# Gate tiles one pair ahead, and the B and C products between half units, in the Mamba-2 part of a two-layer decoder step

## The chip, the cores and the metric

The kernel is one program on one core of a Trainium2 chip. The metric is device time in microseconds (us), from one launch of the whole program. Three runs of the kernel before gave 2372.0, 2373.55 and 2376.2 us; the median is 2373.55.

Five engines work side by side, each with its own instruction queue: TensorE (PE, matrix products into PSUM banks), VectorE (DVE), ScalarE (ACT), GpSimd (POOL) and SyncE (SP, which here only starts the weight loads). They meet at counters (semaphores): an instruction waits until a counter has reached a value, and everything behind it on the same engine waits with it.

## The reference, cut to what matters

One step of a hybrid decoder for 512 prompt tokens and 64 sample tokens (8 sequences of 8), 576 columns in all. Layer 0 is half a SwiGLU, a Mamba-2 mixer and half a SwiGLU; layer 1 has sliding-window attention in the mixer's place. The change is in the mixer alone:

```python
proj = h @ w_in
z, xbc, dt_raw = proj[..., :D_INNER], proj[..., D_INNER:D_INNER + CONV_DIM], proj[..., D_INNER + CONV_DIM:]
xc = silu(conv_b + sum(xin[:, k:k + L] * conv_w[k] for k in range(4)))     # gives x, B and C
dt = softplus(dt_raw + dt_bias);  acs = cumsum(dt * a)                     # within chunks of 128
y_diag = einsum(C B^T * decay, x * dt);  states = einsum(B, decay_to_end, x * dt)
y_off = einsum(C, h_in, exp(acs))
y = (y_diag + y_off + d_skip * x) * silu(z)
y = rmsnorm over each of 4 groups of y, times gate_norm
out = y @ w_out
```

All is float32. A projection is made as three products of two-part operands (high and low part), so each weight tile has to be split before use.

## The kernel before

**Units.** Weights come in units of 1024 by 128, half a megabyte each, one output tile of 128 features each. SP loads a unit into `wraw`; ACT writes its high part to `whi` (`split_hi`, L974, once the unit two before has been multiplied); DVE writes the low part to `wlo` (`split_lo`, L1413); PE then runs 48 products of 288 columns (L494 for a whole unit, L531 where `half_unit` does it in two halves of 24). There are two slots, so a unit is split while the one before it is multiplied. `units_done` counts finished units, and `evicted` counts output tiles that have been taken out of PSUM.

**Stages of the mixer.** `b_and_c` multiplies the unit of dt, then 8 units of B and C (c = 0 to 3 are B's groups, c = 4 to 7 are C's). Behind each unit DVE and ACT take the tile out (`conv_in`, L1647 to L1651), run the convolution (L1133, L1662), a tanh (L1122) and the product that ends it (`conv_out`, L1668, L1670). The softplus of dt is spread over ACT and DVE in two parts; DVE's second part (L1717 to L1722) is queued after its work for c = 5, and L1722 raises `dt_dve` to 7. Then comes `heads`, in PE's order:

- unit x0, then `turn_dt` (dt transposed, L688, L689), then `b_c_products`: for each of 4 groups B transposed (L676, L677) and C B^T (L680, L682); behind group 0's the running sums of dt (`cumulate`, L695 to L699). ACT copies B and the sums out (`keep_b`, `keep_cumulated`), DVE masks C B^T (`mask_cb`, L1734, L1737).
- 16 bodies, p = 0 to 15, each for one pair of heads. For p below 15 PE does: first half of unit x(p+1), `turn_x(p)` (x transposed, L710, L711), second half, `states(p)` (L723, L728), first half of unit z(p), `turn_states(p)` (L736), second half, `outputs(p)` (L746 to L763). Body 15 has no x; z15's halves stand before and after `states(15)`.
- In bodies 5, 9 and 13 PE also sums the squares of a finished group (`group_sum`, L810, L811), and ACT turns the sum into 1/rms with two table loads in bodies 4, 8 and 12 (`group_rstd`, L1260, L1263).

**DVE's order in body p:** `conv_in` of x(p+1), `split_lo`, the chain of states (L1772, L1775), the product of the decays and the mask (L1805), the convolution of x(p+1), the sample states (L1811), `conv_out` of x(p+1), **the eviction of z(p) (L1821)**, then `gated(p)`: L1781 to L1784 out of PSUM, L1789, **the gate's own product (L1791)**, which waits for ACT's tanh of z(p) (L1231), and L1795; then `weighted(p+1)` (L1752 to L1764, which makes `xdd`, read by `states(p+1)`), and `split_lo` of the next unit but one.

**POOL in body p:** it scales the sample states (L2053), loads rows of sums (L2044), stores states (L2065, L2066), waits for z(p)'s eviction, adds body p-1's squares (L2083), in bodies 5 to 14 multiplies one finished tile by its group's 1/rms (L2072, two tiles in body 15), and starts the loads of the next states (L2017, L2020). In three bodies it also spreads B over sequences (L2089).

After the scan `mixer_out` multiplies by w_out: for each tile ACT writes `yhi`, DVE `ylo` (L1863), and PE's first product waits for `ylo`.

Of the kernel before, what the change touches and what calls it, by code (L numbers as in the profile page):

```python
# [17 lines left out]
ALU = mybir.AluOpType  # L18
# [117 lines left out]
def build(nc, w, x_in, params, consts, att_consts, dt_params, conv_state, ssm_state, ssm_state_t, cache_kt, cache_v,  # L136
          cache_kv, y_out, ssm_p_out, ssm_s_out, conv_p_out, conv_s_out, kwin_p_out, vwin_p_out, kv_kept_out,
          kv_new_out, cum_rows):
    with ExitStack() as ctx:
# [341 lines left out]
        def _(pe):  # L481
# [179 lines left out]
            def b_c_products():  # L661

                pe.wait_ge(rstd_ready, NORM["dt"] + 1)
                for g in range(GROUPS):
                    b = 2 + 3 * (g % 2)
                    pe.wait_ge(conv_done, 2 * (GROUPS + g) + 2)
                    if g == 0:
                        pe.wait_ge(evicted, TILE["xz"] + 3)
                    if g == 1:
                        cumulate()  # L670
                        pe.wait_ge(cum_kept, 5)
                    if g >= 2:
                        pe.wait_ge(b_kept, 2 * g - 2)
                        pe.wait_ge(cb_kept, 2 * g - 2)
                    for c in range(NC):
                        pe.transpose(bank[b][:, c * L:(c + 1) * L], BT[:, g, c * L:(c + 1) * L], ident)  # L676
                    pe.transpose(bank[b + 1][0:S, 0:P], BT[:, g, SEQ:T], ident).then_inc(b_turned, 1)  # L677
                    for c in range(NC):
                        cols = slice(c * L, (c + 1) * L)
                        pe.matmul(bank[b + 2][:, cols], BT[:, g, cols], CT[:, g, cols], start=True, stop=True)  # L680
                    pe.wait_ge(b_kept, 2 * g + 2)
                    pe.matmul(bank[b + 1][0:S, P:P + S], BT[:, g, SEQ:T], CT[:, g, SEQ:T], start=True,  # L682
                              stop=True).then_inc(cb_done, 1)

            def turn_dt():
                pe.wait_ge(dt_dve, 7)
                for c in range(NC):
                    pe.transpose(bank[7][:, c * 64:(c + 1) * 64], dtp[:, c * L:(c + 1) * L], ident[0:64, 0:64])  # L688
                pe.transpose(bank[7][0:S, 256:320], dtp[:, SEQ:T], ident[0:64, 0:64]).then_inc(dt_turned, 1)  # L689

            def cumulate():

                pe.wait_ge(dt_kept, 2)
                for c in range(NC):
# [7 lines left out]
            def turn_x(p, first):  # L702

                pe.wait_ge(conv_done, 2 * (2 * GROUPS + p) + 2)
                if not first:
                    pe.wait_ge(hT_ready, p)
                if not first:
# [58 lines left out]
            def heads():  # L766
                n, m = PLAN["xz"], TILE["xz"]

                def body(p, g, first=False, more=True, stats=None):


                    if more:
                        pe.wait_ge(evicted, m + 2 * p + 3)
                        half_unit(n + 1, 2 * p, 0, 0)
# [3 lines left out]
                    if first:  # L778
                        half_unit(n + 1, 0, 0, 1)
# [186 lines left out]
        def _(act):  # L966
# [157 lines left out]
            def b_and_c():  # L1124
# [3 lines left out]
                for c in range(2 * GROUPS):  # L1128
# [6 lines left out]
                    split_hi(n + c + 2, 0)  # L1135
                    if c:
                        act.wait_ge(conv_done, 2 * c)
                    conv_act(c, acc_c)
                    if c in (0, 3):
# [18 lines left out]
            def keep_b():  # L1158
                for g in range(GROUPS):
                    b = 2 + 3 * (g % 2)  # L1160
                    if g == 1:
                        keep_cumulated()
                    act.wait_ge(b_turned, g + 1)
                    act.activation(Btm[:, g, 0:NC, :], bank[b][:, :].rearrange("p (c n) -> p c n", c=NC),
                                   ACT.Copy).then_inc(b_kept, 1)
                    act.activation(Btm[0:S, g, NC, :], bank[b + 1][0:S, 0:P], ACT.Copy).then_inc(b_kept, 1)
# [43 lines left out]
            def heads():  # L1210
                n = PLAN["xz"]

                def body(p, first=False, more=True, stats=None):
                    if more:
                        past_rows(p + 1, p + 1 + 2 * GROUPS)
                        split_hi(n + 3, 2 * p)
                        conv_tap(p + 1, p + 1 + 2 * GROUPS, TILE["xz"] + 2 * p + 1)
# [6 lines left out]
                    if more:  # L1224
                        if not first:
                            act.wait_ge(z_ready, p)
# [1057 lines left out]
```

## Time and profile before

| | us |
|---|---|
| median of three runs | 2373.55 |
| the profiled execution's own time | 2373.24 |
| its span, first to last instruction | 2371.4 |
| busy in the span: PE, DVE, ACT, POOL | 2289.3, 1674.5, 1039.2, 354.9 |
| mean granted TensorE clock, of full speed | 0.984 |

The page has one line per group of instructions with busy time and idle time before it, the chain of work that ended last, and the span in 40 slices. The timeline has one line per instruction (equal ones in a row are merged): start, length, engine, line of the kernel, operation, what it writes from what, and in brackets how long the engine was idle before it and what released it. Lengths overlap their neighbours by some 0.1 us, so an instruction's cost in a row of others is read from start to start. The mixer lies between 410 and 860 us of the span.

### The profile page before, as it was taken

How to read it: one execution, taken by the hardware profiler on the slowest of the kernel's cores; microseconds unless marked ns; L12 is line 12 of the kernel's file. 1: busy time of each engine (PE TensorE's matmuls, PEld its weight loads, DVE VectorE, ACT ScalarE, POOL GpSimd, SP SyncE). 2: the span in 40 equal slices, each digit the busy share in tenths (PEclk: the TensorE clock that was granted, in tenths of full speed). 3: DMA queues.
4: the chain of work that ended last, by engine and by line, in shares of the span. 5: the costliest groups of instructions: out<-in, count | busy, mean ns of one | idle time of the engine just before them, and what ended most of it. 6: DMA issues, size and time to landing. Idle time of an engine off the chain costs nothing.

```text
span 2371.4 us, 45875 instructions
## 1 busy us (share of the span) xinstructions
PE 2289.3 (97%) x17251; PEld 2226.9 (94%) x17251; DVE 1674.5 (71%) x2615; ACT 1039.2 (44%) x1804; POOL 354.9 (15%) x312
## 2 busy tenths in 40 slices
PE   8999999989999899999999999999998899999997
PEld 8999999988888799999999999999997799999997
DVE  7999933668889844999952489996246459999622
ACT  5444522445666633444432344444236424444412
POOL 0000011214455422000012100000123240000011
PEclk9999999999999999999999999999999899999998
DMA  3222222335455422222222312222231012222222
GB/s 135 89 88 89 88 91 89 128 101 163 158 168 170 135 89 98 80 88 88 89 90 88 105 64 99 88 89 88 89 122 40 24 60 90 99 88 88 88 90 75
DMA packets 63653, 230.57 MB, mean 97 GB/s; under 512 B 7392, under 2 KB 7520, under 8 KB 63392
## 3 DMA queue, kind: packets, MB, share of 16 engines
q1 hardware_dynamic: 52560, 187.72, 23.0%
q0 software_dynamic: 10704, 41.10, 5.6%
q8 instruction: 67, 1.10, 0.2%
q10 hardware_dynamic: 288, 0.37, 0.0%
q14 instruction: 34, 0.28, 0.0%
HBM read 216.57 MB, written 14.56 MB: 97 GB/s over the span
## 4 chain that ended last, share of the span: by engine, by line
PE 79%; DVE 8%; issue 6%; ACT 4%; POOL 1%; DMA 1%; DVEq 0%; POOLq 0%; ACTq 0%; SPq 0%
PE psum L494 36%; PE psum L568 30%; PE psum L531 8%; ACT hhi L1010 1%; PE psum L728 1%; POOL probs L2135 1%; PE psum L723 1%; DVE part L1483 1%; DVE hloB L1478 1%; DVE cacc L1662 1%; DVE opraw_own L1445 1%; PE psum L922 1%; ACT th L1122 1%; DVE wlo L1413 1%; DVE wlo L1455 0%
## 5 line engine op out<-in xcount | busy, mean ns | idle before, releaser
L1413 DVE TENSOR_TENSOR wlo<-wraw,whi 128x1024 fp32r<-128x1024 f32 x197 | 270.0, 1371 | 323.1 <-ACT whi L974 318.6
L974 ACT ACTIVATE whi<-wraw 128x1024 fp32r<-128x1024 f32 x189 | 199.9, 1057 | 584.1 <-PE psum L494 557.5
L568 PE MATMUL psum<-Blo,whi 128*128 128x288 f32 x1216 | 363.0, 299 | 0.0
L568 PE MATMUL psum<-Bhi,wlo 128*128 128x288 f32 x1216 | 360.8, 297 | 0.0
L568 PE MATMUL psum<-Bhi,whi 128*128 128x288 f32 x1216 | 359.1, 295 | 0.0
L494 PE MATMUL psum<-hhi,whi 128*128 128x288 f32 x1408 | 304.0, 297 | 1.5 <-issue 1.3
L494 PE MATMUL psum<-hhi,wlo 128*128 128x288 f32 x1408 | 302.8, 296 | 0.0
L568 PE MATMUL psum<-Bhi,ophi_own 128*128 128x288 f32 x912 | 271.5, 298 | 13.4 <-DVE part L1483 7.7
L568 PE MATMUL psum<-Blo,ophi_own 128*128 128x288 f32 x912 | 269.2, 295 | 0.0
L568 PE MATMUL psum<-Bhi,oplo_own 128*128 128x288 f32 x912 | 268.5, 294 | 0.0
L568 PEld LDWEIGHTS psum<-Bhi,whi 128*128 128x128 f32 x1216 | 229.8, 189 | 0.0
L494 PEld LDWEIGHTS psum<-hhi,whi 128*128 128x128 f32 x1408 | 225.7, 189 | 3.6 <-issue 2.1
L568 PEld LDWEIGHTS psum<-Blo,whi 128*128 128x128 f32 x1216 | 228.7, 188 | 0.0
L568 PEld LDWEIGHTS psum<-Bhi,wlo 128*128 128x128 f32 x1216 | 228.6, 188 | 0.0
L494 PEld LDWEIGHTS psum<-hhi,wlo 128*128 128x128 f32 x1408 | 225.9, 189 | 0.0
L494 PE MATMUL psum<-hloB,whi 128*128 128x288 f32 x1024 | 220.3, 296 | 0.0
L568 PEld LDWEIGHTS psum<-Bhi,ophi_own 128*128 128x128 f32 x912 | 171.0, 188 | 17.0 <-DVE part L1483 8.2
L2006 POOL TENSOR_TENSOR sqsum<-x 128x576 f32<-128x576 f32 x6 | 6.9, 1145 | 1195.7 <-DVE x L1624 1138.4
L1483 DVE TENSOR_TENSOR part<-psum,part 128x288 f32<-128x288 f32 x380 | 172.5, 454 | 5.2
L1003 ACT ACTIVATE ophi_own<-opraw_own 128x512 fp32r<-128x512 f32 x152 | 96.2, 633 | 181.1 <-DVE opraw_own L1445 181.1
L568 PEld LDWEIGHTS psum<-Bhi,oplo_own 128*128 128x128 f32 x912 | 171.7, 188 | 0.0
L568 PEld LDWEIGHTS psum<-Blo,ophi_own 128*128 128x128 f32 x912 | 171.4, 188 | 0.0
(312 smaller groups left out, 5085.6 us busy)
## 6 DMA issues: line engine op xcount, KB each, us to landing
wraw<-w SPq DMA_DIRECT2D x349, 512.0 KB, 3.4
A<-cum_rows POOLq DMA_DIRECT2D x16, 576.0 KB, 4.0
h0s<-ssm_state POOLq DMA_DIRECT2D x16, 512.0 KB, 4.9
h0T<-ssm_state_t POOLq DMA_DIRECT2D x16, 512.0 KB, 5.2
ssm_s<-h0s POOLq DMA_DIRECT2D x16, 512.0 KB, 3.8
x<-x_in SPq DMA_DIRECT2D x8, 288.0 KB, 7.2
y<-ybuf SPq DMA_DIRECT2D x8, 288.0 KB, 2.7
kv_kept<-cache_kv POOLq DMA_DIRECT2D x1, 1920.0 KB, 8.9
```

Source lines behind the costliest of these rows:

```text
L494: last = pe.matmul(acc[:, 2 * pair + half, 0:HALF], wt[s][:, k * P:(k + 1) * P], m(k0 + k)[:, half * HALF:(half + 1) * HALF], start=start ...
L531: last = pe.matmul(acc[:, 2 * pair + half, 0:HALF], wt[s][:, k * P:(k + 1) * P], m[:, k, half * HALF:(half + 1) * HALF], start=k == 0 and ...
L568: last = pe.matmul(of_p[p], wt[:, cols], m[:, p, k, :], start=k == 0 and i == 0, stop=k == NK // 2 - 1 and i == 2)
L723: last = pe.matmul(bank[2][:, c * P:(c + 1) * P], xdd[:, c, :], Btm[:, g, c, :], start=True, stop=True)
L728: last = pe.matmul(bank[3 + b][:, :], xdd[seqs, NC, :], Bm[seqs], start=True, stop=True)
L922: last = pe.matmul(acc[:, 2 * d + half, 0:HALF], wt[s][:, k * P:(k + 1) * P], src[:, k, half * HALF:(half + 1) * HALF], start=k == 0 and i ...
L974: act.activation(whi[n % 2][:], wraw[RAW[n]][:], ACT.Copy).then_inc(weights_hi, 1)
L1003: act.activation(hi, raw, ACT.Copy).then_inc(op_hi, 1)
L1010: act.activation(hhi[:, i, :], hid(i), ACT.Copy).then_inc(h_hi, 1)
L1122: act.activation(th[:, 0:CLEN], cacc[:, 0:CLEN], ACT.Tanh).then_inc(conv_tanh, 1)
L1413: dve.tensor_tensor(wlo[n % 2][:], wraw[RAW[n]][:], whi[n % 2][:].bitcast(F32), ALU.subtract).then_inc(weights_lo, 1)
L1483: dve.tensor_tensor(out, of_p[p], other, ALU.add).then_inc(part_ready, 1)
```

## The change

What it does:

- **Gate one pair ahead.** The units come as x0, z0, x1, z1, up to x15, z15. Body p multiplies x(p+1) and z(p+1), and body 15 multiplies nothing. DVE evicts z(p+1) where it evicted z(p), and runs the gate's product for p+1 (`gate`) directly behind that, ahead of `gated(p)`, out of which it is taken. z0 has its eviction and gate before body 0.
- **dt.** `turn_dt` stands between the halves of the unit c = 6, in bank 4; `keep_dt` is DVE's first work for c = 6. `cumulate` stands between the units c = 7 and x0.
- **B and C products.** One group each between the halves of c = 7, x0 and z0, and one behind z0, all in banks 4 to 7. `keep_b`, `keep_cumulated` and `mask_cb` are spread likewise over ACT and DVE.
- **POOL** stores the sums before it waits for the last C, and takes `keep_rows(0)` after the first load of rows; in a body it waits for z(p+1)'s eviction.
- ACT's and DVE's last split of the scan now belongs to w_out's second unit, whose split in `mixer_out` goes.

```diff
 def b_and_c():                                  # PE
-                    unit(PLAN["bc"] + c, 0, NK, (c + 1) % 2, tiles_of(xhi), tiles_of(xlo), 0, True, True)
+                    half_unit(PLAN["bc"] + c, 0, (c + 1) % 2, 0)
+                    if c == 6:
+                        turn_dt()
+                    if c == 7:
+                        b_c_product(0)
+                    half_unit(PLAN["bc"] + c, 0, (c + 1) % 2, 1)
...
             def turn_dt():
                 pe.wait_ge(dt_dve, 7)
+                pe.wait_ge(rstd_ready, NORM["dt"] + 1)
...
 body(p) of heads()                              # PE
                     if more:
-                        pe.wait_ge(evicted, m + 2 * p + 3)
-                        half_unit(n + 1, 2 * p, 0, 0)
+                        pe.wait_ge(evicted, m + 2 * p + 4)
+                        half_unit(n + 2, 2 * p, 0, 0)
...
                     turn_x(p, first)
-                    if more and not first:
-                        half_unit(n + 1, 2 * p, 0, 1)
-                    if not more:
-                        pe.wait_ge(evicted, m + 2 * p + 3)
-                        half_unit(n + 1, 2 * p, 0, 0)
+                    if more:
+                        half_unit(n + 2, 2 * p, 0, 1)
                     states(p, g)
                     if more:
-                        pe.wait_ge(evicted, m + 2 * p + 4)
-                        half_unit(n + 2, 2 * p, 0, 0)
-                        turn_states(p)
-                        half_unit(n + 2, 2 * p, 0, 1)
-                    else:
-                        half_unit(n + 1, 2 * p, 0, 1)
-                        turn_states(p)
+                        pe.wait_ge(evicted, m + 2 * p + 5)
+                        half_unit(n + 3, 2 * p, 0, 0)
+                    turn_states(p)
+                    if more:
+                        half_unit(n + 3, 2 * p, 0, 1)
                     outputs(p, g)
...
+                cumulate()
                 pe.wait_ge(evicted, m)
                 half_unit(n, 0, 1, 0)
+                b_c_product(1)
                 half_unit(n, 0, 1, 1)
-                turn_dt()
-                b_c_products()
+                pe.wait_ge(evicted, m + 1)
+                half_unit(n + 1, 0, 0, 0)
+                b_c_product(2)
+                half_unit(n + 1, 0, 0, 1)
+                b_c_product(3)
...
 b_and_c()                                       # DVE
+                    if c == 6:
+                        keep_dt()
+                    if c == 7:
+                        mask_cb(0)
                     dve.wait_ge(units_done, n + c + 1)
...
 gated(p)                                        # DVE
-                    dve.wait_ge(z_tanh, p + 1)
-                    dve.scalar_tensor_tensor(yall[:, p, :], th[:, 0:T], 1.0, yall[:, p, :], ALU.add,
-                                             ALU.mult).then_inc(z_ready, 1)
...
 body(p)                                         # DVE
-                    dve.wait_ge(units_done, n + 2 * p + (3 if more else 2))
-                    if p >= 3:
-                        dve.wait_ge(gsum_step, p - 2)
-                    dve.scalar_tensor_tensor(halves(yall[:, p, :]), out_of(0), 0.5, halves(rstd[:]), ALU.mult,
-                                             ALU.mult).then_inc(evicted, 1)
+                        evict_z(j)
+                        gate(j)
                     gated(p)
```

## Rows read from the trace of the kernel before

**Rows 1.** The page: busy time, and the chain that ended last.
```profile
PE 2289.3 (97%) x17251; PEld 2226.9 (94%) x17251; DVE 1674.5 (71%) x2615; ACT 1039.2 (44%) x1804; POOL 354.9 (15%) x312
PE 79%; DVE 8%; issue 6%; ACT 4%; POOL 1%; DMA 1%; DVEq 0%; POOLq 0%; ACTq 0%; SPq 0%
```

**Rows 2.** Timeline, 468 to 496 us: units c = 6 on, with dt's last softplus step.
```profile
468.62 0.50 PE L494 MATMUL psum<-xhi,whi 128*128 128x288 f32 x2 [1.43 <-DVE wlo L1413]
476.26 0.51 DVE L1722 TENSOR_SCALAR dtp<-dtp,dtprm 32x576 f32<-32x576 f32 x1
482.69 0.50 PE L531 MATMUL psum<-xhi,whi 128*128 128x288 f32 x2 [1.05 <-DVE wlo L1413]
490.47 0.63 PE L676 MATMUL psum<-cst,BT 128*128 128x128 f32 x4 [0.71 <-DVE cbuf L1651]
495.46 0.66 PE L676 MATMUL psum<-cst,BT 128*128 128x128 f32 x4 [1.10 <-ACT dend L1175]
```

**Rows 3.** Timeline, PE: the first states, and the first product of w_out.
```profile
512.17 2.08 PE L723 MATMUL psum<-Btm,xdd 128*128 128x128 f32 x8 [3.92 <-DVE xdd L1764]
826.77 0.82 PE L494 MATMUL psum<-yhi,whi 128*128 128x288 f32 x2 [6.28 <-DVE ylo L1863]
```

**Rows 4.** Windows after both: length, busy by engine (count), granted clock, DMA.
```profile
512.17:521.30 9.13, 9.12 (x33) 7.40 (x34) 8.91 (x13) 6.99 (x15) 3.46 (x4) 0.50 0.41 148
826.77:831.90 5.13, 5.13 (x21) 5.13 (x22) 5.13 (x6) 5.13 (x8) 3.02 (x4) 0.51 0.18 68
```

**Rows 5.** Timeline: body 5 from z5's eviction to the states of body 6.
```profile
625.64 0.75 DVE L1821 SCALAR_TENSOR_TENSOR yall<-psum,rstd 128x576 f32<-128x576 f32 x1
626.48 1.43 POOL L2083 TENSOR_TENSOR gsum<-gsum,yall 128x576 f32<-128x576 f32 x1 [0.84 <-DVE yall L1821]
627.87 1.79 POOL L2072 TENSOR_TENSOR yall<-yall,gsum 128x576 f32<-128x576 f32 x1
628.31 1.98 DVE L1791 SCALAR_TENSOR_TENSOR yall<-th,yall 128x576 f32<-128x576 f32 x1
632.86 1.21 DVE L1413 TENSOR_TENSOR wlo<-wraw,whi 128x1024 fp32r<-128x1024 f32 x1
633.48 1.05 PE L723 MATMUL psum<-Btm,xdd 128*128 128x128 f32 x8
```

**Rows 6.** Timeline: the same stretch one body later.
```profile
644.99 0.75 DVE L1821 SCALAR_TENSOR_TENSOR yall<-psum,rstd 128x576 f32<-128x576 f32 x1
645.77 0.69 ACT L1231 ACTIVATE th<-yall 128x576 f32<-128x576 f32 x1 [0.72 <-DVE yall L1821]
646.59 1.45 POOL L2083 TENSOR_TENSOR gsum<-gsum,yall 128x576 f32<-128x576 f32 x1
647.09 2.81 DVE L1789 TENSOR_TENSOR sqsum<-sqsum,yo 128x448 f32<-128x448 f32 x1
647.98 1.43 POOL L2072 TENSOR_TENSOR yall<-yall,gsum 128x576 f32<-128x576 f32 x1
653.27 1.16 PE L723 MATMUL psum<-Btm,xdd 128*128 128x128 f32 x8 [0.31 <-DVE xdd L1764]
```

**Rows 7.** Timeline: other DVE products that start while POOL is in a product.
```profile
707.34 2.14 DVE L1789 TENSOR_TENSOR sqsum<-sqsum,yo 128x448 f32<-128x448 f32 x1
707.54 1.44 POOL L2072 TENSOR_TENSOR yall<-yall,gsum 128x576 f32<-128x576 f32 x1
821.12 2.75 POOL L2072 TENSOR_TENSOR yall<-yall,gsum 128x576 f32<-128x576 f32 x2
821.98 2.38 DVE L1789 TENSOR_TENSOR sqsum<-sqsum,yo 128x448 f32<-128x448 f32 x1
```

**Rows 8.** Timeline: body 8, whose ACT work ends in the group's 1/rms.
```profile
690.09 0.69 ACT L1256 ACTIVATE yall<-yall 128x576 f32<-128x576 f32 x1 [4.11 <-DVE yall L1795]
696.59 1.22 DVE L1413 TENSOR_TENSOR wlo<-wraw,whi 128x1024 fp32r<-128x1024 f32 x1 [2.11 <-ACT whi L974]
```

**Rows 9.** Timeline: z14's eviction, and the states of body 15.
```profile
804.04 0.75 DVE L1821 SCALAR_TENSOR_TENSOR yall<-psum,rstd 128x576 f32<-128x576 f32 x1
811.40 1.16 PE L723 MATMUL psum<-Btm,xdd 128*128 128x128 f32 x8 [1.21 <-DVE xdd L1764]
```

More of the change, by code:

```diff
@@ new lines, in b_and_c, with b_c_product @@
+                    half_unit(PLAN["bc"] + c, 0, (c + 1) % 2, 0)
[4 more added lines that the diff above has]
+                    half_unit(PLAN["bc"] + c, 0, (c + 1) % 2, 1)
+            def b_c_product(g):
+                pe.wait_ge(conv_done, 2 * (GROUPS + g) + 2)
+                if g == 1:
+                    pe.wait_ge(cum_kept, 5)
+                if g:
+                    pe.wait_ge(b_kept, 2 * g)
+                    pe.wait_ge(cb_kept, 2 * g)
+                for c in range(NC):
+                    pe.transpose(bank[5][:, c * L:(c + 1) * L], BT[:, g, c * L:(c + 1) * L], ident)
+                pe.transpose(bank[6][0:S, 0:P], BT[:, g, SEQ:T], ident).then_inc(b_turned, 1)
+                for c in range(NC):
+                    cols = slice(c * L, (c + 1) * L)
+                    pe.matmul(bank[7][:, cols], BT[:, g, cols], CT[:, g, cols], start=True, stop=True)
+                pe.wait_ge(dt_kept, 2)
+                pe.matmul(bank[4][0:S, 0:S], BT[:, g, SEQ:T], CT[:, g, SEQ:T], start=True, stop=True).then_inc(cb_done, 1)
@@ L704, in turn_x @@
                 pe.wait_ge(conv_done, 2 * (2 * GROUPS + p) + 2)
-                if not first:
+                if first:
+                    pe.wait_ge(b_kept, 2 * GROUPS)
+                    pe.wait_ge(cb_kept, 2 * GROUPS)
+                else:
                     pe.wait_ge(hT_ready, p)
-                if not first:
                     pe.wait_ge(y_step, 5 * p - 2)
@@ L1156, in softplus, with keep_b @@
                     act.activation(r[:], ln[:], ACT.Exp, scale=-1.0).then_inc(dt_act, 1)
[L1158 to L1166, printed above, removed]
+            def keep_b(g):
+                act.wait_ge(b_turned, g + 1)
+                act.activation(Btm[:, g, 0:NC, :], bank[5][:, :].rearrange("p (c n) -> p c n", c=NC),
+                               ACT.Copy).then_inc(b_kept, 1)
+                act.activation(Btm[0:S, g, NC, :], bank[6][0:S, 0:P], ACT.Copy).then_inc(b_kept, 1)
             def keep_cumulated():
@@ L1224, in body @@
                     if more:
-                        if not first:
-                            act.wait_ge(z_ready, p)
+                        act.wait_ge(z_ready, p + 1)
                         conv_act(p + 1 + 2 * GROUPS)
-                    split_hi(n + 4 if more else n + 3, 2 * p)
-                    act.wait_ge(evicted, TILE["xz"] + 2 * p + (5 if more else 4))
-                    act.wait_ge(conv_done, 2 * ((p + 1 if more else p) + 2 * GROUPS) + 2)
-                    act.activation(th[:, 0:T], yall[:, p, :], ACT.Tanh).then_inc(z_tanh, 1)
-                    if more:
+                        split_hi(n + 5, 2 * p)
+                        gate(p + 1)
                         square(p)
@@ L1236, in body, with gate @@
                         group_rstd(stats, 3)
+                def gate(p):
+                    act.wait_ge(evicted, TILE["xz"] + 2 * p + 4)
+                    act.wait_ge(conv_done, 2 * (p + 2 * GROUPS) + 2)
+                    act.activation(th[:, 0:T], yall[:, p, :], ACT.Tanh).then_inc(z_tanh, 1)
                 def skip(p):
@@ L1242, in skip @@
                     act.activation(yd[:], xs[:], ACT.Copy, scale=column(G_D, p)).then_inc(skip_ready, 1)
+                keep_b(1)
                 split_hi(n + 2, 0)
-                keep_b()
+                keep_b(2)
+                exponentials(0)
                 conv_act(2 * GROUPS)
-                exponentials(0)
+                keep_b(3)
+                split_hi(n + 3, 0)
+                gate(0)
                 skip(0)
@@ L1789, in gated, with evict_z, gate @@
                     dve.tensor_tensor(yd[:, L:T], yd[:, L:T], yo[:, L:T], ALU.add).then_inc(y_step, 1)
+                    dve.wait_ge(y_step, 5 * p + 4)
+                    dve.wait_ge(z_ready, p + 1)
+                    dve.tensor_tensor(yall[:, p, :], yd[:], yall[:, p, :], ALU.mult).then_inc(y_step, 1)
+                def evict_z(p):
+                    dve.wait_ge(units_done, n + 2 * p + 2)
+                    if p >= 3:
+                        dve.wait_ge(gsum_step, p - 2)
+                    dve.scalar_tensor_tensor(halves(yall[:, p, :]), out_of(0), 0.5, halves(rstd[:]), ALU.mult,
+                                             ALU.mult).then_inc(evicted, 1)
+                def gate(p):
                     dve.wait_ge(z_tanh, p + 1)
@@ L2066, in body @@
                     pool.dma_start(ssm_s_out[:, p, :, :].rearrange("b q n -> q b n"), h0s[:]).then_inc(hs_stored, 16)
-                    pool.wait_ge(evicted, m + 2 * p + (5 if more else 4))
+                    if more:
+                        pool.wait_ge(evicted, m + 2 * p + 6)
                     if p:
@@ L2215 @@
         gate_up_units(I["ffn1_w_gu"][0]), units(I["ffn1_w_down"][0]),
[L2216 removed]
+        units(wdt), units(wbc), np.stack([ux, uz], 1).reshape(-1, P, UNIT * P), w_out,
         gate_up_units(I["ffn2_w_gu"][0]), units(I["ffn2_w_down"][0]), units(I["w_kv"]),
```

90 lines of the change are left out of this document (33 added, 57 removed).

## The prediction

> **What bounds the kernel now.** I read the page first: PE is busy for 97% of the span and carries 79% of the chain that ended last [rows 1]. The change neither adds nor takes away a product, so it can only move the time in which PE waits or runs at the lower clock. I went through PE's timeline over the mixer for such places, and then through DVE, ACT and POOL around each. Four kinds are there. Around the products of B and C PE waits 1.05, 0.71 and 1.10 us [rows 2]. Before the first states it waits 3.92 us for `xdd`, and the clock that is granted then is 0.50 for 9.13 us (1.2 instead of 2.4 GHz) [rows 3, 4]. In the bodies it hardly waits, but it is a close thing: from z5's eviction to z6's is 19.35 us (644.99 less 625.64), and `xdd` is there 7.22 us after the eviction, where PE takes up the states at 7.84 us [rows 5]; a body later DVE is late and PE waits 0.31 us [rows 6]. Last, behind the scan PE waits 6.28 us [rows 3]. So DVE's path from the eviction to `xdd` has 0.6 us to spare in each body. That is the number to keep in mind.
>
> **Up to the eviction in body 0.** Everything before DVE's second softplus step stands as it was, so its times can be taken over. The unit c = 6 starts at 468.62. Two units and the 1.05 us wait fill the time to 482.69, which makes 6.5 us a unit and 3.25 us a half [rows 2]. PE reaches `turn_dt` at 471.9. It waits there for `dt_dve` 7, and L1722, which raises it, ends at 476.77 [rows 2]. **PE stands for 4.9 us in the middle of a unit.** Behind it are queued the second half, the unit c = 7 and all else; DVE, which has `keep_dt` ahead of c = 6's eviction, and ACT follow from there. Before, `turn_dt` came two units later and found dt ready.
>
> The clock: after 3.92 us of waiting it was at half for 9.13 us, in which eight products took 2.08 us against 1.05 us at full clock [rows 3 to 5], so some 4.3 us were lost. After 6.28 us it was at half for 5.13 us, 2.3 us lost [rows 3, 4]. After the 1.43 us at 468.62 the pair of products takes 0.50 us and nothing is lost [rows 2]. A wait of 4.9 us followed by ordinary half units is nearest to the second; I take 2.3, with 0 and 4.3 as ends.
>
> What goes: I walked PE's new order with the durations of before. Each product of B and C has a half unit (3.25 us) between it and the next, and the copy and the mask it waits for take about 0.9 us each, so the 0.71 and 1.10 go. The 1.05 (a split behind the softplus) goes, since DVE catches up during the stall. The 3.92 goes too: `exponentials(0)` no longer waits behind four copies, x1's second half covers `weighted(0)`, and `xdd` is ready about 0.8 us before PE wants it. With it goes its low clock, 4.3. That is 6.8 + 4.3 = 11.1 us. By the eviction in body 0 PE has also done one unit more (z1), 6.5 us. So this eviction comes 4.9 + 2.3 + 6.5 - 11.1 = 2.6, with rounding **2.7 us later**; ends 0.4 and 4.7. POOL's `keep_rows(0)` behind the loads and its earlier store of the sums end well before body 0 needs them: nothing. SP loads the same units two ahead: nothing. ACT's and DVE's spread copies are the same instructions, covered by half units: nothing, and up to 1 us if that cover is gone.
>
> **In the bodies.** Let T be the start of z's eviction. PE's order is the same, with z(p+1) for z(p). DVE's is not: the gate's product now stands directly behind the eviction. It waits for ACT's tanh, which starts at T + 0.78 and takes 0.69 [rows 6], so the gate starts at T + 1.6, after about 0.8 us in which DVE has nothing it may do. POOL started L2083 at T + 0.84 and goes on with L2072, in all till T + 3.65 at 1.43 each [rows 5, 6]. The gate reads two tiles of SBUF. What happens to such a product when POOL is in one is in the trace: L1791 took 1.98 us, ending as L2072 does plus its own run [rows 5], where it has 0.75 us elsewhere. Does it get in between POOL's two? L1789 started at 647.09 inside L2083 and ended at 649.90, behind L2072 (649.41) [rows 6]. So did the one at 707.34, and the one at 821.98, which sat out two of L2072 [rows 7]. Three of three are **held through both**.
>
> So in bodies 5 to 14 the gate ends at T + 3.65 + 0.6 = 4.25 (0.49 us ran after release for 448 columns [rows 6], 0.6 for 576). L1781 to L1784 follow: 1.44 us (L1789 starts 2.10 after L1821 [rows 6], less 0.66 for the eviction), to 5.69. L1789, free now, takes 0.64, to 6.33. L1795 and `weighted` take 2.57 (from L1791's end at 630.29 to 632.86 [rows 5]), to T + 8.9, and PE starts 0.13 later, at T + 9.0 in place of 7.84. **PE waits 1.2 us more in such a body.** Nothing gives it back: the evictions and splits behind it shift alike, and the next eviction hangs on PE's `outputs`.
>
> The sum, interval by interval from z(p)'s place to the next. After 5, 6, 7, 9, 10, 11 and 13: 7 x 1.2 = 8.4. In two of these POOL's L2089 catches L1789 as well, 0.45 each: 0.9. What before already loses to late DVE work in three of them (0.31 at 653.27 [rows 6] and the like) is inside the 1.2: less 1.2. After 8 and 12, PE has the group's sum first and arrives at 9.1, so `xdd` costs nothing; but ACT's square waits for L1795, which ends 1.5 us later than now, and ACT is the late one there: it starts the square at 690.09 and lets DVE's split wait 2.11 us [rows 8]. Chain, `turn_states` and PE follow: 2 x 1.4 = 2.8. After 4, the same with 1.1 us to spare: 0.4. Bodies 0 to 3 have only L2083 or nothing; the gate is free at T + 2.85 and `xdd` at T + 7.5, inside 7.84: 0. Together 8.4 + 0.9 - 1.2 + 2.8 + 0.4 = **11.3 us**; ends -1.2 (not held, below) and 20 (below).
>
> **Behind z14's place.** Before, `xdd` for body 15 was there at T + 7.2 and the states at T + 7.36, with z15's halves around [rows 9]. Now it is there at T + 8.9, nothing stands between, and POOL's last three products and DVE's behind them hang on it as before: 1.7 later. The gate is no longer there after L1789: 0.85 less. The unit z15 (6.5 us) is off PE but was never what w_out's first product waited for, so its absence gives nothing here; it was counted above where it went. PE's own waits (about 5 us, then 2.7) will bring the low clock to `states` and `outputs`. From 3.2 us, `outputs` may become 6, still about as late as POOL. I take +0.8 us; ends -1 and 2.5. The split taken out of `mixer_out` is made in body 14 instead, in covered time: nothing.
>
> **Sum:** 2.7 + 11.3 + 0.8 = 14.8 us on the execution of 2373.24 us, which is 0.3 under the median of the runs. I predict **2388 us**, and for this case alone 2382 to 2394.
>
> **Rivals.**
> (1) *DVE gets in between POOL's two products.* Then the gate ends at T + 2.85 in every body, as in bodies 1 to 4, `xdd` at T + 7.5, inside PE's 7.84. The loop then costs nothing and loses the 1.2 us of late DVE work: -1.2, with +0.4 for ACT's later square; the tail is about -0.5. Sum 2.7 - 0.8 - 0.5 = 1.4: **2374.6 us**, not slower by what counts. It decides for this side if a waiting DVE product starts before POOL's next; against it stand rows 6 and 7, for it only that no gate has yet stood there. The Trainium skill ("SBUF — State Buffer", Who interferes with whom) says that whichever of a DVE product with two SBUF inputs and a GpSimd product issues first has the shared port pair for the whole instruction while the other blocks. The rows agree on the blocking. Taken literally, first come first served would give the port to DVE after L2083, which is this rival's time; the three held products speak against that reading.
> (2) *The clock falls in the bodies too.* A wait of 1.2 us stands beside the states, of which half are small. If half clock follows, each fall costs some 2.3 us [rows 4]. For four bodies that is 9 us: **2397 us**. Against it: a wait of 1.43 us brought none [rows 2], nor did 1.21 us before the states of body 15 [rows 9].
> (3) *Faster.* The gate is not held, the clock does not fall after the stall (-2.3), and the last body shortens PE's wait by the whole 1 us. Sum 0.4 - 1.2 - 1 = -1.8: 2371.5 us. To be faster by more than 0.2% it would need 3 us more, for which I find no place; the 4.9 us stall is fixed by counters.
>
> **Chances.** Forecast 0.62, (1) 0.2, (2) 0.1, (3) and unseen gains 0.08. The range leaves out most of (2)'s upper part and the gains: 2371.5 to 2394. A measurement here can tell about 0.2% (4.7 us) from no change. Slower by more than that, over 2378.3: 0.72. Within: 0.21. Faster: 0.07.
>
> **What would show it.** In the profile after, PE waits near 472 for DVE's L1722 (some 5 us), with a clock of 0.50 behind; no wait of 3.92 before the first states; from body 5 on the gate's product lasts about 2.6 us and L1789 0.64; `states` start at T + 9.0 with a wait named `xdd` in seven bodies. If the gate lasts 1.2 us in those bodies, (1) is right and the loop term falls. The prediction is wrong altogether if PE doesn't stop at `turn_dt`.

## The result, and the profile after

The changed kernel takes 2381.02 us (median of 8 runs, 2379.5 to 2384.72), the kernel before 2373.24 in the runs beside it. The ratio is 1.0033, with a 95% interval of 1.0022 to 1.0044. So it is **7.8 us slower**. I had predicted 14.8 us more, 2388.0 us. The measured time lies inside the whole range, 2371.5 to 2394, and 1 us below the narrower one for the forecast's own case, 2382 to 2394.

The profiled execution's span is 2378.2 us against 2371.4: 6.8 us more. I cut both traces at the same events, and the difference falls into four parts; behind them it is -0.2 us. T is the start of the eviction in a body, as in the prediction (z(p) before, z(p+1) after).

| stretch | before | after | difference | predicted |
|---|---|---|---|---|
| start of the unit c = 6 | 468.62 | 466.91 | -1.7 | 0 |
| from there to T of body 0 | 59.27 | 60.78 | **+1.5** | +2.7 |
| T of body 0 to T of body 14 | 276.15 | 283.99 | **+7.8** | +11.3 |
| from there to w_out's first product | 22.73 | 22.05 | **-0.7** | +0.8, with what follows |

The -1.7 is nothing that the change was made for. Before, PE waited 2.12 us for `wlo` until 446.30, and the clock was 0.76 over the next 6.70 us; after, it waited 2.48 us until 445.75, and the clock stayed at 1.00 (windows below, the changed kernel's first: 48 products in 6.70 us against 39). The prediction's list of waits lacks this one. Over all the kernels of this document it falls out either way: after this wait, of 1.65 to 2.62 us, six of thirteen traces show 0.75 or 0.76, seven show 1.00. So some 1.5 us of any difference between two single traces can come from here.

```profile
445.75:452.45 6.70, 6.62 (x48) 6.38 (x48) 6.29 (x13) 2.50 (x3) 0.74 (x2) 1.00 0.24 81
446.30:453.00 6.70, 6.70 (x39) 6.70 (x40) 6.30 (x13) 2.51 (x3) 0.74 (x2) 0.76 0.24 81
```

The page: busy time, and the chain that ended last (answers rows 1). PE's own part of the chain fell from 79% to 73%, DVE's rose from 8% to 11%.

```profile
PE 2292.1 (96%) x17251; PEld 2227.6 (94%) x17251; DVE 1672.7 (70%) x2615; ACT 1038.6 (44%) x1804; POOL 356.0 (15%) x312
PE 73%; DVE 11%; issue 9%; ACT 5%; POOL 1%; DVEq 0%; DMA 0%; POOLq 0%; ACTq 0%
```

Four of PE's waits in the mixer by what ended them: total us, times, longest.

```profile
PE psum L713 <- DVE yo L1791: 8.7, 5, 3.7
PE psum L687 <- DVE dtp L1732: 4.8, 1, 4.8
PE psum L494 <- DVE ylo L1877: 4.1, 1, 4.1
PE psum L726 <- DVE xdd L1771: 2.9, 2, 2.4
```

The line numbers have moved. L687 is `turn_dt`, L713 `turn_x`, L726 the first of the states. On DVE the eviction is L1805, the gate L1810, the products out of PSUM L1788 to L1791, the product with D's part L1796 (L1789 before), y's last L1799. POOL's sum of squares is L2098, its product by 1/rms L2087. The longest list is not the one I had named: PE waits for `yo` at `turn_x`, not for `xdd` at the states.

**At `turn_dt`** (timeline, answers rows 2): PE stands 4.80 us for dt. Then the window from there to 480.30 (length, busy by engine, granted clock, DMA) has a clock of 0.67: half speed up to about 478.6, full speed from 479.2. Before the first states nothing waits now, and the window that was at 0.50 in rows 4 is at 1.00.

```profile
475.13 0.46 PE L687 MATMUL psum<-cst,dtp 64*128 64x64 f32 x4 [4.80 <-DVE dtp L1732]
476.22 0.68 PE L531 MATMUL psum<-xlo,whi 128*128 128x288 f32 x2
516.18 1.05 PE L726 MATMUL psum<-Btm,xdd 128*128 128x128 f32 x8
```
```profile
475.13:480.30 5.17, 5.17 (x29) 5.08 (x30) 0.55 (x2) 0.00 (x0) 0.00 (x0) 0.67 0.02 6
512.17:521.30 9.13, 9.13 (x68) 8.25 (x67) 7.35 (x16) 5.38 (x15) 1.91 (x1) 1.00 0.30 98
```

**In body 5** (timeline; answers rows 5, T = 627.56): the gate asks at T + 1.50 and lasts 2.87 us, until both of POOL's products are over. `turn_x` then waits 1.59 us for L1791.

```profile
627.56 0.75 DVE L1805 SCALAR_TENSOR_TENSOR yall<-psum,rstd 128x576 f32<-128x576 f32 x1
628.48 1.45 POOL L2098 TENSOR_TENSOR gsum<-gsum,yall 128x576 f32<-128x576 f32 x1
629.06 2.87 DVE L1810 SCALAR_TENSOR_TENSOR yall<-th,yall 128x576 f32<-128x576 f32 x1 [0.75 <-ACT th L1238]
629.87 1.44 POOL L2087 TENSOR_TENSOR yall<-yall,gsum 128x576 f32<-128x576 f32 x1
633.40 0.63 PE L713 MATMUL psum<-cst,xs 128*128 128x128 f32 x4 [1.59 <-DVE yo L1791]
637.17 1.05 PE L726 MATMUL psum<-Btm,xdd 128*128 128x128 f32 x8
```

**In body 6** (timeline; answers rows 6, T = 648.68): the gate gets in between. It lasts 1.45 us, and it is POOL's second product that is stretched, from 1.44 to 1.97. `turn_x` waits 0.18 us.

```profile
649.56 1.45 POOL L2098 TENSOR_TENSOR gsum<-gsum,yall 128x576 f32<-128x576 f32 x1
650.19 1.45 DVE L1810 SCALAR_TENSOR_TENSOR yall<-th,yall 128x576 f32<-128x576 f32 x1 [0.75 <-ACT th L1238]
650.96 1.97 POOL L2087 TENSOR_TENSOR yall<-yall,gsum 128x576 f32<-128x576 f32 x1
653.11 0.63 PE L713 MATMUL psum<-cst,xs 128*128 128x128 f32 x4 [0.18 <-DVE yo L1791]
```

All fourteen intervals, from T of body p to T of the next:

| body | 0 | 1 | 2 | 3 | 4 | 5 | 6 | 7 | 8 | 9 | 10 | 11 | 12 | 13 |
|---|---|---|---|---|---|---|---|---|---|---|---|---|---|---|
| before | 19.35 | 19.35 | 19.33 | 19.34 | 20.38 | 19.35 | 19.91 | 19.61 | 20.72 | 19.34 | 19.35 | 19.76 | 21.02 | 19.34 |
| after | 19.35 | 19.63 | 19.63 | 20.41 | 20.85 | 21.12 | 19.71 | 19.85 | 20.85 | 21.14 | 19.63 | 19.82 | 20.87 | 21.13 |

Only bodies 5, 9 and 13 have the long gate (2.87, 2.87, 2.88 us), and these three carry 5.4 of the 7.8 us.

**Behind the scan** (timeline and window; answers rows 3 and 9): the two waits stand bare, what follows runs at half clock (0.50 over 10.46 us), and w_out's first product comes no later behind T than before.

```profile
816.00 0.63 PE L713 MATMUL psum<-cst,xs 128*128 128x128 f32 x4 [3.72 <-DVE yo L1791]
819.14 2.08 PE L726 MATMUL psum<-Btm,xdd 128*128 128x128 f32 x8 [2.40 <-DVE xdd L1771]
833.73 0.82 PE L494 MATMUL psum<-yhi,whi 128*128 128x288 f32 x2 [4.14 <-DVE ylo L1877]
```
```profile
819.14:829.60 10.46, 10.44 (x59) 6.90 (x59) 5.01 (x7) 0.88 (x2) 5.58 (x5) 0.50 0.51 167
```

### The profile page after: what moved, and what is told of

The parts are those of the page before. It is cut to its first block, busy times and chain, and to the rows that moved or that the text cites. A ratio compares the mean times of both kernels' runs of the same rounds, so it can differ in the third digit from the quotient of the medians.

```text
span 2378.2 us, 45881 instructions
## 1 busy us (share of the span) xinstructions
PE 2292.1 (96%) x17251; PEld 2227.6 (94%) x17251; DVE 1672.7 (70%) x2615; ACT 1038.6 (44%) x1804; POOL 356.0 (15%) x312
## 4 chain that ended last, share of the span: by engine, by line
PE 73%; DVE 11%; issue 9%; ACT 5%; POOL 1%; DVEq 0%; DMA 0%; POOLq 0%; ACTq 0%
PE psum L494 35%; PE psum L568 25%; PE psum L531 8%; DVE part L1489 1%; DVE wlo L1461 1%; DVE opraw_own L1451 1%; DVE opraw L1451 1%; ACT hhi L1011 1%; PE psum L731 1%; POOL probs L2150 1%; PE psum L726 1%; DVE hloB L1484 1%; PE psum L923 1%; DVE cacc L1668 1%; DVE wlo L1419 0%
```

## The experiments

The expectations number an interval by the tile evicted at its start, z(p+1): their interval 6 is body 5, 10 is body 9, 14 is body 13. (From T1 to T15, which the first calls fifteen intervals, there are fourteen.) Each kernel is the changed one with the edit shown. Ratios are to the kernel before, timed on the same chip (2373.6 us for the first four, 2374.5 for the next four, 2374.1 for the last three).

**The gate's place.** Two kernels move the gate's product on DVE: back to where it stood (behind L1796), or behind `weighted`.

```diff
 body(p), gated(p)                               # DVE
                         evict_z(j)
-                        gate(j)
...
                     dve.tensor_tensor(yd[:, L:T], yd[:, L:T], yo[:, L:T], ALU.add).then_inc(y_step, 1)
+                    if p < NX - 1:
+                        gate(p + 1)
```

> The changed kernel with one part undone: the gate's product of z(p+1) goes back into gated(p), between L1796 and L1799; z is still projected and evicted a pair ahead. Theory A (the loop loses 7.8 us of its 284.0 because the gate, placed behind the eviction, is held by POOL's products and pushes the last product out of PSUM past turn_x): the fifteen intervals from T1 to T15 fall to about 276, turn_x waits no more, and the time falls by about 7.5 us, to 2373.5. Rival B (the loop loses because z is a pair ahead, whatever the gate's place): the intervals stay near 284 and the time near 2381.

Measured 2372.48 us, ratio 0.9995 (0.9986 to 1.0004). The loop of fourteen intervals takes 275.49 us (after: 283.99).

```diff
 body(p)                                         # DVE
                         evict_z(j)
-                        gate(j)
...
                         weighted(j, False)
                         split_lo(n + 5, 2 * p)
+                        gate(j)
```

> The changed kernel with the gate's product of z(p+1) moved off DVE's path from the eviction to xdd: it stands behind weighted(p+1) and the split that follows. Theory A: as for the gate in gated, the loop falls to about 276 and, since xdd comes some 0.6 us earlier in every body, the 1.2 us of late DVE work that the kernel before had is gone too: about 275, and the time falls by 8 to 9.5 us, to 2372. Rival E (the gate is only late somewhere else: conv_in of the next x follows it and PE waits for that before the next half unit): the loop keeps 0.5 us or more a body, 7 us in all, and the time stays near 2380.

Measured 2370.92 us, ratio 0.9990 (0.9981 to 0.9999); the loop takes 274.69 us. The timeline of its body 5 has the gate at 0.74 us, and nothing in front of `turn_x`:

```profile
626.27 1.43 POOL L2098 TENSOR_TENSOR gsum<-gsum,yall 128x576 f32<-128x576 f32 x1 [0.48 <-DVE yall L1805]
627.67 1.80 POOL L2087 TENSOR_TENSOR yall<-yall,gsum 128x576 f32<-128x576 f32 x1
629.53 0.60 PE L713 MATMUL psum<-cst,xs 128*128 128x128 f32 x4
633.21 0.74 DVE L1810 SCALAR_TENSOR_TENSOR yall<-th,yall 128x576 f32<-128x576 f32 x1
```

The whole loop term hangs on this one instruction's place. Both kernels keep the stall at `turn_dt` (4.79 us), and still the first is level with the kernel before: so the rest of the change, stall included, costs nothing in sum.

**POOL's part in it.** One kernel lets POOL wait for the gate between its two products; one leaves the second product out of bodies 5 to 14, so that ten tiles are not multiplied by 1/rms.

```diff
 body(p)                                         # POOL
+                    if more and finish:
+                        pool.wait_ge(z_ready, p + 2)
                     for t in finish:
```

> The changed kernel, and POOL in bodies 5 to 14 waits for the gate's product (z_ready) between its two products L2098 and L2087. Theory A (in three intervals of 21.13 us the gate sits out both of POOL's products, and only there turn_x waits 1.6 us): the gate lasts 1.4 us in every one of them, the three intervals fall to about 19.7 each, and the time falls by about 4.4 us, to 2376.6; the other intervals stay. Rival D (these intervals are long because DVE and POOL come late out of the interval before, which has the group's sum): the three stay above 20.5 and the time within 1.5 us of the changed kernel's.

Measured 2376.92 us, ratio 1.0014 (1.0004 to 1.0023). Bodies 5, 9 and 13 fall from 21.1 to 19.8 us, 4.0 us in all, so theory A has these three right. It had the others unchanged, and they rise by 2.7 us together (body 6 to 20.71, since POOL ends later). The profiled execution, of 2380.95 us, was the slowest of its runs: the loop's gain in it, 1.4 us, is not that of the median.

```diff
 body(p)                                         # POOL
                     for t in finish:
                         pool.wait_ge(grstd, t // 4 + 1)
-                        pool.tensor_tensor(yall[:, t, :], yall[:, t, :], gsum[:, t // 4, :], ALU.mult).then_inc(yn_ready, 1)
+                        if more:
+                            pool.sem_inc(yn_ready, 1)
+                        else:
+                            pool.tensor_tensor(yall[:, t, :], yall[:, t, :], gsum[:, t // 4, :],
+                                               ALU.mult).then_inc(yn_ready, 1)
```

> The changed kernel; POOL's product of one finished tile by its group's 1/rms is left out of bodies 5 to 14 (a bare increment stands there, so those ten tiles are not multiplied by 1/rms; body 15 keeps its two). Theory (the gate is held behind POOL's second product in three intervals, which the transposes of x and the states then wait for, 1.5 to 1.8 us each): the gate takes 1.4 us in every interval from the second on, ending with POOL's sum of squares; the intervals 6, 10 and 14 fall from 21.13 to 19.6 us, and the interval 7 from 19.71 to 19.6. The group intervals 5, 9 and 13 stay at 20.85 and the loop loses 4.6 to 5.3 us: 2376 us. Rival (the gate's place itself costs, by the 0.75 us that DVE stands idle in front of it, whatever POOL does): the intervals 6, 10 and 14 keep 0.8 us or more above 19.6, and the time is 2378.5 us or more. Second rival (as predicted: both POOL products together set the whole 7.8 us): without the second product the others fall as well, to 19.35, and the time is 2373 us.

Measured 2378.15 us, ratio 1.0018 (1.0009 to 1.0027). Bodies 5, 9 and 13 go to 19.76, 19.77 and 19.77 us, as the theory said and against both rivals: the gate's place costs 0.3 to 0.4 us a body with one product beside it, 1.8 with a hold through two. The time is 2 us above the 2376 expected. Bodies 7 and 11 rose from 19.85 and 19.82 to 20.46 and 20.40, since POOL's spreading of B now comes earlier and stretches L1799 to 2.1 us in place of 1.5.

**POOL's products elsewhere.** Ahead of the stores, planned for 3.8 to 0.9 us before the eviction (in the trace they begin 3.4 to 6.1 us before it):

```diff
 body(p)                                         # POOL
                         keep_rows(p + 1, p + 1 + 2 * GROUPS, m + 2 * p + 2)
+                        products(p, finish)
                     pool.wait_ge(h_step, 4 * p + 4)
...
-                    if more:
-                        pool.wait_ge(evicted, m + 2 * p + 6)
-                    if p:
-                        add_square(p - 1)
-                    for t in finish:
...
```

> The changed kernel; in the bodies before the last POOL makes its two products ahead of its stores of the states, some 3.8 to 0.9 us before the eviction instead of 0.8 to 4.2 us behind it. All the work is kept. Theory (what the loop loses is the gate's waiting for POOL, and nothing else): the gate takes 0.75 us in all intervals, and the loop goes back to some 276 us from 284: 2373.5 us. Rival (the collision only moves: the convolution's products on DVE, which read two tiles of SBUF, are then held for 1.4 to 2.9 us where DVE has 1.2 us of idle time to give, so the eviction comes later by 0.2 to 1.7 us in each of 13 intervals): 2381 us or more.

Measured 2383.11 us, ratio 1.0035 (1.0023 to 1.0046): the rival. The gate takes 0.76 us everywhere, but the collision has moved. In body 7 the three taps of the convolution take 5.29 us instead of 2.60, the eviction is late, and PE waits 2.55 us for it (timeline):

```profile
661.03 5.29 DVE L1668 SCALAR_TENSOR_TENSOR cacc<-cbuf,prm,cacc 128x600 f32<-128x600 f32 x3
662.02 1.40 POOL L2101 TENSOR_TENSOR gsum<-gsum,yall 128x576 f32<-128x576 f32 x1
663.40 1.39 POOL L2095 TENSOR_TENSOR yall<-yall,gsum 128x576 f32<-128x576 f32 x1
668.91 0.63 PE L531 MATMUL psum<-xhi,whi 128*128 128x288 f32 x2 [2.55 <-DVE yall L1805]
```

The second kernel leaves the products where they are and only drops POOL's wait for the eviction in front of them:

```diff
 body(p)                                         # POOL
-                    if more:
-                        pool.wait_ge(evicted, m + 2 * p + 6)
                     if p:
                         add_square(p - 1)
```

> The changed kernel; POOL doesn't wait for the eviction of the next gate tile before its sum of squares, but goes on as soon as its stores of the states are issued, 0.1 to 0.9 us behind the eviction. In the changed kernel the gate got in after the first of POOL's two products where that one had started 0.83 to 0.88 us behind the eviction, mostly after standing at the counter, and was held through both where it started at 0.91 or later, straight after the store. Theory A (what counts is the start of POOL's first product): the gate gets in after it in all intervals but 6, 10 and 14, up to 0.7 us earlier than now; these three stay as they are and the time is 2380 us. Theory B (what counts is that POOL stood at a counter in front of it): the gate is held through both in every interval from the sixth on, for 1.9 to 2.9 us, the transposes of x wait 0.5 to 1.6 us in ten intervals, and the time is 2385 us or more.

Measured 2420.59 us, ratio 1.020 (1.0186 to 1.0214). That is above what either theory gives, and for a reason that neither names. In most bodies POOL's products now lie in front of the eviction and hold `conv_out` (L1674) through both, 3.85 us in body 8 in place of 0.69; each eviction comes later, and with it everything: PE waits 31.7 us for the 14 evictions in place of 3.0. In body 5 they lie behind it, and there the hold of the gate can be judged: POOL's first product starts at T + 0.78, straight behind its store, and the gate is held through both, 2.73 us (timeline, bodies 5 and 8):

```profile
635.09 0.75 DVE L1805 SCALAR_TENSOR_TENSOR yall<-psum,rstd 128x576 f32<-128x576 f32 x1
635.87 1.45 POOL L2096 TENSOR_TENSOR gsum<-gsum,yall 128x576 f32<-128x576 f32 x1
636.60 2.73 DVE L1810 SCALAR_TENSOR_TENSOR yall<-th,yall 128x576 f32<-128x576 f32 x1 [0.75 <-ACT th L1238]
637.26 1.45 POOL L2085 TENSOR_TENSOR yall<-yall,gsum 128x576 f32<-128x576 f32 x1
...
702.36 3.85 DVE L1674 SCALAR_TENSOR_TENSOR xs<-th,cacc 128x512 f32<-128x512 f32 x1 [1.56 <-ACT th L1123]
702.88 1.42 POOL L2096 TENSOR_TENSOR gsum<-gsum,yall 128x576 f32<-128x576 f32 x1
704.24 1.41 POOL L2085 TENSOR_TENSOR yall<-yall,gsum 128x576 f32<-128x576 f32 x1
707.06 0.85 PE L531 MATMUL psum<-xhi,whi 128*128 128x288 f32 x2 [3.37 <-DVE yall L1805]
```

Theory A, by the first product's start alone, falls with body 5: 0.78 is earlier than all that let DVE in. Theory B fits bodies 5 and 6, the only two of this run in which it can be judged (in body 6 the gate takes 3.56 us, POOL's first product starting at T + 1.62). Against it stands body 6 of the changed kernel, where POOL's product follows its store within 0.01 us (T + 0.88) and the gate still gets in. What decides it is left open.

**`turn_dt`'s place.** One unit later, between the halves of c = 7, with `keep_dt` behind it:

```diff
 b_and_c()                                       # PE
-                    if c == 6:
-                        turn_dt()
                     if c == 7:
+                        turn_dt()
                         b_c_product(0)
```

> The changed kernel with dt transposed one unit later, between the halves of c = 7 directly ahead of the first product of B and C, and DVE's copy of dt behind its conv_out for c = 5. Theory A (PE's 4.8 us at turn_dt and the half clock behind it are lost in full): no wait at turn_dt, no clock of 0.50 there, at most 1 us of new waiting before the running sums; the time falls by 5 to 6.5 us, to about 2375.5. Rival C (DVE and ACT only catch up during that stop, and without it the same time is lost in later waits of the prologue): new waits of 3 us or more between 475 and 520, and the time falls by less than 3 us.

Measured 2376.03 us, ratio 1.0011 (1.0001 to 1.0020). There is no wait and no half clock; from the start of c = 6 to T of body 0 it takes 54.38 us (after: 60.78), so 6.4 us go. The loop gave 3.4 back (287.36 us): the gate was held through both in bodies 5, 7, 9, 12 and 13, two more than in the changed kernel. POOL's first product started at 0.92 us or later behind the eviction in all five, and at 0.86 or earlier in the others. Why it came late in two more bodies isn't shown; I take it to be the shift of the whole scan against the loads and stores.

**Both.** The gate behind `weighted`, and dt later:

> The changed kernel with two edits at once: dt turned between the halves of c = 7 instead of c = 6, and the gate's product behind the next pair's weighted x instead of directly behind the eviction. Theory (two separate causes): dt later saved 5.0 us and the later gate 10.1 us when each was alone (2376.0 and 2370.9 from 2381.0); one lies before 520 us of the span, the other between 530 and 830, so they add up: 2365.9 us, a ratio to the kernel before of 0.997. In the profile: no wait at the transposes of dt, no half clock before 800 us, the gate's product 0.74 us long some 7.8 us behind the eviction. Rival (they share a stretch: with dt later the loop had two more intervals with a long gate, so the phase of the loop changes with the prologue): the savings don't add, and the time is 2369.5 us or more.

Measured **2363.93 us** (2361.96 to 2366.2), ratio 0.9956 (0.9942 to 0.9969): it beats both kernels, by 10.5 us the one before. Together they saved some 17 us from the changed kernel, alone 5.0 and 10.1. By the ratios, 0.0022 and 0.0043 below the changed kernel's 1.0033 give 0.9968, inside the measured interval: they add up. With the gate out of the way the 3.4 us that dt's edit had lost in the loop don't come. The windows up to T of body 0, over the fourteen intervals, and on to w_out's first product:

```profile
460.00:521.27 61.27, 60.35 (x476) 57.06 (x474) 47.07 (x89) 34.43 (x66) 11.03 (x20) 1.00 0.30 100
521.27:796.49 275.22, 271.37 (x2257) 243.79 (x2252) 249.46 (x394) 174.90 (x335) 125.50 (x136) 1.00 0.51 166
796.49:818.13 21.64, 10.46 (x71) 6.71 (x67) 18.54 (x28) 6.59 (x12) 12.22 (x11) 0.66 0.40 125
```

> Dt later, the gate behind weighted x, and POOL's two products ahead of its stores, all at once. If the first two add up (2365.9 us) and POOL's products cost less in their new place than behind the eviction, where they still stretch the product with D's part and the last product of y in some intervals (the loop took 274.7 us with 19.35 us as the shortest interval and about 1 us more in each of the three with a group's sum, so at best 273.9): 2365 us. If the products hold up the convolution instead, by 0.2 to 1.7 us in each of 13 intervals: 2369 to 2385 us.

Measured 2380.77 us, ratio 1.0024 (1.0014 to 1.0035). POOL's products ahead of the stores take back 17 us here: PE waits 12.2 us for the 14 evictions, where the kernel without that move has 3.0.

**z15's place.** The last two kernels stand on the fast one and move half or all of the unit z15 into body 15, where the 1.63 and 3.48 us are waited.

```diff
 body(p)                                         # PE
                     if more:
                         half_unit(n + 2, 2 * p, 0, 1)
+                    else:
+                        half_unit(n + 1, 2 * p, 0, 1)
                     states(p, g)
...
-                    if more:
+                    if p < NX - 2:
                         half_unit(n + 3, 2 * p, 0, 1)
```

> Both edits as before (dt later, the gate behind weighted x), and of the unit z15 the second half is moved from body 14 to body 15, between the transposes of x and the states; its eviction stands ahead of DVE's products out of PSUM in body 15 and its gate behind the product with D's part, the split of w_out's second unit goes back to behind the scan. All the work is kept. PE waits there for 1.63 us at the transposes, 3.48 us before the states and 6.1 us for w_out's first ylo, at the lower clock in between. Theory (the last eviction, and with it weighted x and all of body 15, stands half a unit later than it must, and nothing is given back behind it): the half unit takes 3.25 us out of the chain and lies in the wait before the states; the eviction and gate add some 0.8 us to DVE's last chain. 2363.9 less 2.5 is 2361.4 us. Rival (the prediction's statement that z15's place gives nothing, since w_out's first product never waited for it): 2363.9 us, no gain.

> As the kernel with half of z15 in body 15, but both halves stand there, around its states, as in the kernel before; body 14 has only x15's halves. Theory (PE needs work between the states of body 14 and its transposes of states, which wait for DVE's chain of states): taking the first half out of that place too brings a wait of some 2 to 3 us there, so the second half unit gives little: 2360 to 2362 us. Rival (z15's place gives nothing): 2363.9 us. If both halves gave their whole 3.25 us: 2358 us.

Measured 2365.07 (ratio 0.9960, 0.9946 to 0.9974) and 2364.5 us (0.9959, 0.9946 to 0.9973): no gain, the rival both times. The waits moved with the work. In the second, body 14 waits for DVE's states and ACT's copy of them, and w_out's product waits longer at the end, 7.09 us in place of 6.08 (timeline, PE):

```profile
788.06 0.90 PE L738 MATMUL psum<-cst,hst 128*128 128x128 f32 x3 [3.05 <-DVE hst L1790]
791.21 1.65 PE L754 MATMUL psum<-CT,hT 128*128 128x128 f32 x6 [1.23 <-ACT hT L1225]
817.55 0.82 PE L494 MATMUL psum<-yhi,whi 128*128 128x288 f32 x2 [7.09 <-DVE ylo L1891]
```

## Why the prediction was right in kind and too large

- **The stall at `turn_dt`: right.** 4.9 us predicted, 4.80 measured, from the counters alone. Its clock: 0.67 over 5.17 us is 1.7 us lost, against 2.3 taken.
- **What goes in front of body 0: right, a little more than counted.** The waits of 1.05, 0.71, 1.10 and 3.92 us are gone. The low clock that went with the last was worth 4.6 us by the same sum (0.50 of 9.13), not 4.3. With the smaller loss at `turn_dt` that brings 2.7 down to about 1.8; measured 1.5.
- **Held through both in each of bodies 5 to 14: wrong.** This is the step that failed: "three of three". It was three of ten, in bodies 5, 9 and 13. The trace of before had shown it. I had found my three cases by their length (2.1 to 2.8 us); a product that gets in shows nothing. In body 5 of the kernel before, the row of L1789 that I didn't look at (timeline, DVE) is

```profile
627.75 0.64 DVE L1789 TENSOR_TENSOR sqsum<-sqsum,yo 128x448 f32<-128x448 f32 x1
```

  It starts inside L2083 (to 627.91) and ends at 628.39, after L2072 has started (627.87): it got in between, and L2072 was the stretched one, 1.79 us in rows 5. In bodies 5 to 14 of before eight products got in and two did not, body 6 (rows 6) and body 9 (rows 7); the third of my cases is body 15. Rival (1) was thus right for seven of the ten bodies, and its rule as the Trainium skill has it ("SBUF — State Buffer", Who interferes with whom), that whichever issues first has the port and the other blocks, fits those seven and not the other three. So neither answer holds for all of them.
- **The deadline: missed.** I compared the shifted chain with the states (T + 7.84) and made the wait 1.2 us. L1791 stands in front of that, and `turn_x` wants it at T + 4.10. My own working put its end at T + 5.69, which makes 1.7 us; measured 1.59, and 1.78 for the interval. The same miss made bodies 1 and 2 "inside 7.84: 0": even a gate held for one product brings L1791 to T + 4.24 and costs 0.28 us each.
- **Sizes by body.** 7 x 1.2 = 8.4 for bodies 5, 6, 7, 9, 10, 11 and 13, with the 0.9 and the -1.2 beside it 8.1, came out as 5.7: 3 x 1.78 and four between -0.2 and 0.3. Body 3 had 0 and cost 1.07, since POOL's spreading of B stretched L1796 to 1.20 and L1799 to 1.48. Body 4 had 0.4 and cost 0.47. Bodies 8 and 12 had 1.4 each and cost 0.13 and -0.15: the gate got in there, so y's last product, for which ACT's square waits, ended at T + 5.66 against T + 5.5 before, and not 1.5 us later.
- **The last body.** z15's absence gives nothing: held, by both kernels that moved it. Predicted 0.8, measured -0.7, and the low clock after w_out's first product was 4.2 us long, not 5.1. My lower end was -1. The later `xdd` did not reach w_out's product: in body 14 POOL's products let the gate in, so the last `xdd` ended at T + 7.41, not 8.9.
- **How far luck came in.** Two errors pulled against each other: too many bodies with a held gate, and too low a price for one. Three bodies at my 1.2 us would have been 3.6 us. Seven at the measured 1.78 would have turned the 8.4 into 12.5, the loop into 15.4 and the forecast into 2392. The direction rests on three bodies that were held as I said; that the 11.3 came as near to 7.8 as it did is in part luck.
- **Rival (2)**, low clock in the bodies: did not come. The waits of 1.59 us left the granted clock over all fourteen intervals at 1.00.

## What to carry to other kernels

Before an instruction is moved ahead of others on its engine, list every reader of everything behind it, with the time at which each wants it; the first deadline, not the best known one, sets the price. When a trace is asked how two engines collide, count the cases that did not collide too: they are the short rows, and the stretched one then stands on the other engine. Two small edits that each won back 5 and 10 us were found by splitting the change, whose sum was slower: a moved gate and an early transpose had hidden 10 us of real gain.

## What the runs showed of the hardware

A DVE product with both inputs in SBUF that meets two POOL products in a row either starts after the first (1.38 to 1.45 us, POOL's second then 1.94 to 1.98) or only after both (2.87 us). In the changed kernel, in before and in the fast one it got in wherever POOL's first had started 0.83 to 0.90 us behind the eviction and not at 0.91 or later, whether DVE asked at T + 1.50 or at T + 2.11, and the same line parts the bodies of the kernels with only the gate or only dt moved and of the two with z15 moved; without POOL's wait it was shut out at 0.78 as well. In that run a DVE product that had started 0.52 us before POOL's (702.36 against 702.88, while POOL was issuing a store) was held for 3.85 us too.

A wait of PE of some 2 us between two units can bring the half clock or not: at 446 us, 2.11 us did in the kernel with the gate behind `weighted` (0.75 over 6.70 us), 2.48 us did not in the changed one (1.00).
